# Whole values at the opening of a feed-forward: ScalarE copies out of PSUM in place of VectorE's sums, and a new order on VectorE

## What was changed

- ScalarE copies the whole normed values of the second half's tiles straight from PSUM, channels 0 to 511 into `t1_p` and 512 to 1023 into `t3_f`, after VectorE has read the tile. VectorE's eight `whole` sums are gone. GpSimd makes the sum for `t1_f` and no longer that for `t3_f`.
- TensorE waits for these copies before it turns tiles 6 and 7 into the same banks, and before the first down product.
- ScalarE's first tap and SiLU of unit 0's first half, and VectorE's other taps, move in between the last turned tiles.
- VectorE's order in units 0 to 2 is laid anew: the low parts of `t3` and `t2` stand between the additions of the down products, those of `t1` and `t4` in unit 2. `low_down(0)` and `high_down(0)` come later.

```diff
 GpSimd
-            pool.wait_ge(xl_done, 2 * TT)
+            pool.wait_ge(xw_done, 4)
             for k in range(4):
-                plus(t3_f[:, k, :], b22[0][:, k, :].bitcast(F32), b22[1][:, k, :].bitcast(F32)).then_inc(tdiff_done, 1)
...
                 minus(t3_f[:, k, :], t3_f[:, k, :], t1_p[:, k, :]).then_inc(tdiff_done, 1)
             for k in range(4):
+                plus(t1_f[:, k, :], b11[0][:, k, :].bitcast(F32), b11[1][:, k, :].bitcast(F32)).then_inc(tdiff_done, 1)
...
 ScalarE
+            def whole_tile(t):
+                act.wait_ge(xl_done, TT + t + 1)
+                if t == 4:
+                    act.wait_ge(wo_mm, TT)
+                cols = slice((t - 4) * P, (t - 3) * P)
+                nc.scalar.activation(t1_p[:, :, cols], turned_tile(4, t)[:, 0:4, :], ACT.Copy)
+                nc.scalar.activation(t3_f[:, :, cols], turned_tile(4, t)[:, 4:8, :], ACT.Copy).then_inc(xw_done, 1)
...
             for t in range(TT):
...
                 nc.scalar.activation(actT_h[:, :, t * P:(t + 1) * P], turned_tile(4, t), ACT.Copy).then_inc(xh_done, 1)
...
+                if t > 4:
+                    whole_tile(t - 1)
+                if t == 5:
+                    first_tap(0, 0, (fhalf_mm, 1))
+                if t == 6:
+                    silu(0, 0)
+            whole_tile(TT - 1)
+
-            first_tap(0, 0, (fhalf_mm, 1))
-            silu(0, 0)
             high_block(1, 0)
             high_ff(0, 0)
-            high_down(0)
             high_block(1, 1)
             first_tap(0, 1, (f_mm, 2))
             silu(0, 1)
+            high_down(0)
             high_block(1, 2)
...
 VectorE
             for t in range(TT):
...
+                if t == 6:
+                    other_taps(0, 0)
                 dve.wait_ge(xh_done, TT + t + 1)
...
-            own(xl_done, 2 * TT)
-            for k in range(4):
-                whole(t1_p, b12, k)
-            other_taps(0, 0)
-            for k in range(2):
-                whole(t1_f, b11, k)
+            low_block(1, 0)
             times_up(0, 0, (fhalf_mm, 2))
-            low_block(1, 0)
             low_ff(0, 0)
+            low_block(1, 1)
+            other_taps(0, 1)
             low_down(0)
-            low_block(1, 1)
-            for k in range(2, 4):
-                whole(t1_f, b11, k)
-            other_taps(0, 1)
             low_block(1, 2)
             times_up(0, 1, (fe_done, 1))
             low_block(1, 3)
             low_ff(0, 1)
-            for k in range(4):
-                low_t3(k)
             other_taps(1, 0)
             add_down(0, 0)
+            low_t3(0)
+            low_t3(1)
             add_down(0, 1)
+            low_t3(2)
+            low_t3(3)
             times_up(1, 0, (fhalf_mm, 4))
             add_down(0, 2)
             low_ff(1, 0)
+            add_down(0, 3)
             low_t2(0)
             low_t2(1)
-            add_down(0, 3)
+            add_down(0, 4)
             low_t2(2)
             low_t2(3)
-            add_down(0, 4)
             other_taps(1, 1)
-            low_t1(0)
-            low_t1(1)
             add_down(0, 5)
-            low_t1(2)
-            low_t1(3)
...
 TensorE, turn_normed(t)
+                if t >= 6:
+                    pe.wait_ge(xw_done, t - 5)
 TensorE, down(u, *tiles)
                     if t == 0:
                         pe.wait_ge(wdl_done, u + 1)
+                        if isinstance(u, int) and u == 0:
+                            pe.wait_ge(xw_done, 4)
```

More of the change, by code:

```diff
@@ L459, in build @@
         wdl_done = sem("wdl_done")
-        whole_done = sem("whole_done")
         tdiff_done = sem("tdiff_done")
+        xw_done = sem("xw_done")
         th_done = sem("th_done")
@@ L738, in plus @@
                 return nc.gpsimd.tensor_tensor(out_, a, b, ALU.add)
-            pool.wait_ge(xl_done, 2 * TT)
+            pool.wait_ge(xw_done, 4)
             for k in range(4):
-                plus(t3_f[:, k, :], b22[0][:, k, :].bitcast(F32), b22[1][:, k, :].bitcast(F32)).then_inc(tdiff_done, 1)
-                pool.wait_ge(whole_done, k + 1)
-                pool.wait_ge(tdiff_done, 2 * k + 1)
                 minus(t3_f[:, k, :], t3_f[:, k, :], t1_p[:, k, :]).then_inc(tdiff_done, 1)
             for k in range(4):
-                pool.wait_ge(whole_done, 4 + k + 1)
-                pool.wait_ge(tdiff_done, 2 * k + 2)
+                plus(t1_f[:, k, :], b11[0][:, k, :].bitcast(F32), b11[1][:, k, :].bitcast(F32)).then_inc(tdiff_done, 1)
+            for k in range(4):
+                pool.wait_ge(tdiff_done, 4 + k + 1)
                 plus(t2_f[:, k, :], t3_f[:, k, :], t1_f[:, k, :]).then_inc(tdiff_done, 1)
             for k in range(4):
-                pool.wait_ge(tdiff_done, 8 + k + 1)
                 minus(t1_f[:, k, :], t1_p[:, k, :], t1_f[:, k, :]).then_inc(tdiff_done, 1)
@@ L754, in _ @@
                 plus(t4_f[:, k, :], b21[0][:, k, :].bitcast(F32), b21[1][:, k, :].bitcast(F32)).then_inc(tdiff_done, 1)
-                pool.wait_ge(tdiff_done, 16 + 2 * k + 1)
+            for k in range(4):
+                pool.wait_ge(tdiff_done, 16 + k + 1)
                 minus(t4_f[:, k, :], t4_f[:, k, :], t2_f[:, k, :]).then_inc(tdiff_done, 1)
@@ L1096, in high_t @@
                     nc.scalar.activation(h[:, k, :], f[:, k, :], ACT.Copy).then_inc(th_done, 1)
-            first_tap(0, 0, (fhalf_mm, 1))
-            silu(0, 0)
+            for t in range(TT):
+                if t < 4:
+                    sum_of_squares(4 + t)
+                act.wait_ge(xT_done, TT + t + 1)
+                nc.scalar.activation(actT_h[:, :, t * P:(t + 1) * P], turned_tile(4, t), ACT.Copy).then_inc(xh_done, 1)
+                if t < 4:
+                    root(4 + t, 5 + t, 2 + t)
+                if t > 4:
[5 more added lines that the diff above has]
+            whole_tile(TT - 1)
             high_block(1, 0)
             high_ff(0, 0)
-            high_down(0)
             high_block(1, 1)
@@ L1109, in _ @@
             high_ff(0, 1)
-            high_t(t3_h, t3_f, lambda k: 2 * k + 2)
+            high_t(t3_h, t3_f, lambda k: k + 1)
             first_tap(1, 0, (fhalf_mm, 3))
@@ L1122, in _ @@
             high_down(1)
-            high_t(t4_h, t4_f, lambda k: 16 + 2 * k + 2)
+            high_t(t4_h, t4_f, lambda k: 20 + k + 1)
             def seven(u, last=False):
@@ L1560, in second_norm, with other_taps @@
                         TT + count)
+            def other_taps(u, half):
+                dve.wait_ge(tap_done, u * 2 + (half + 1))
+                at = half * HALF
+                for i, back in enumerate((1, 2)):
+                    lo = at if half else back
+                    if i:
+                        dve.wait_ge(conv_done, u * 4 + (2 * half + 1))
+                    nc.vector.scalar_tensor_tensor(ffc[:, lo:at + HALF], flat[:, lo - back:at + HALF - back], tap(u, 2 - back),
+                                                   ffc[:, lo:at + HALF], ALU.mult, ALU.add).then_inc(conv_done, 1)
             for t in range(4):
@@ L1578, in _ @@
                     second_norm(4 + t, 5 + t, 2 + t)
-            def other_taps(u, half):
-                dve.wait_ge(tap_done, u * 2 + (half + 1))
-                at = half * HALF
[L1583 to L1588, removed]
             def times_up(u, half, ready):
@@ L1612, in add_down @@
                                             ALU.add).then_inc(d_done, 1)
-            def whole(t_, b, k):
-                nc.vector.tensor_tensor(t_[:, k, :], b[0][:, k, :].bitcast(F32), b[1][:, k, :].bitcast(F32),
-                                        ALU.add).then_inc(whole_done, 1)
             def low_t(i, h, l, f, k, last_read):
@@ L1626, in low_t2 @@
             def low_t2(k):
-                low_t(1, t2_h, t2_l, t2_f, k, 16 + 2 * k + 2)
+                low_t(1, t2_h, t2_l, t2_f, k, 20 + k + 1)
             def low_t1(k):
@@ L1632, in low_t4 @@
             def low_t4(k):
-                low_t(3, t4_h, t4_l, t4_f, k, 16 + 2 * k + 2)
-            own(xl_done, 2 * TT)
-            for k in range(4):
-                whole(t1_p, b12, k)
-            other_taps(0, 0)
-            for k in range(2):
-                whole(t1_f, b11, k)
+                low_t(3, t4_h, t4_l, t4_f, k, 20 + k + 1)
+            low_block(1, 0)
             times_up(0, 0, (fhalf_mm, 2))
-            low_block(1, 0)
             low_ff(0, 0)
+            low_block(1, 1)
+            other_taps(0, 1)
             low_down(0)
-            low_block(1, 1)
-            for k in range(2, 4):
-                whole(t1_f, b11, k)
-            other_taps(0, 1)
             low_block(1, 2)
@@ L1679, in _ @@
             low_down(1)
-            for k in range(4):
-                low_t4(k)
             def seven(u, last=False):
@@ L1689, in seven @@
                 low_block(u, 3)
+                if first:
+                    low_t1(0)
+                    low_t1(1)
                 if not first:
@@ L1692, in seven @@
                 low_block(u, 4)
```

(12 more changed lines are left out.)

## What the kernel has to compute

```python
x = x + merged @ w_o[l]
h2 = rms_norm(x, norm2_g[l])
gate, up = jnp.split(h2 @ w_up[l], 2, axis=-1)          # w_up: 1024 x 5632
x = x + (jax.nn.silu(causal_dwconv(gate, conv_ff_w[l])) * up) @ w_down[l]   # three taps along the tokens
```

## The kernel as it stood

| What | Value |
|---|---|
| Median of 3 runs | 2176.52 us (2174.89 to 2179.28) |
| The profiled execution | 2178.09 us, its span 2176.2 us |
| TensorE matmul busy, whole span | 2072.7 us (95%) |
| VectorE busy, whole span | 1201.4 us (55%) |
| 1500 to 1527 us: busy TensorE, VectorE, ScalarE, GpSimd | 17.89, 25.71, 8.79, 25.19 us |
| 1500 to 1527 us: granted TensorE clock | 0.81 |
| 1600 to 1625 us: busy TensorE, VectorE, ScalarE, GpSimd | 25.00, 19.79, 8.89, 5.12 us |
| 1600 to 1625 us: granted TensorE clock | 1.00 |

### One profiled run, no edit

How to read it: one execution, slowest core, us unless ns; L and a number is a source line. 1 busy time by engine, 2 the same in 40 slices (tenths; PEclk the granted TensorE clock), 3 DMA queues, 4 the chain that set the end, 5 groups by cost and what they waited for, 6 DMA issues and landing times.

```text
span 2176.2 us, 28347 instructions
## 1 busy us (share of the span) xinstructions
PE 2072.7 (95%) x9866; PEld 1671.0 (77%) x9866; DVE 1201.4 (55%) x1864; ACT 759.8 (35%) x1198; POOL 248.3 (11%) x210
## 2 busy tenths in 40 slices
PE   4989979799899999999999999997999999999998
PEld 3956659566588888888788888886788888888886
DVE  6647756477422233233632433436877777777777
ACT  4455744466422111121311232323333333333332
POOL 1002230022200000000000000004411111111110
PEclk7979989899999999999999999998999999999999
DMA  6010000000011111121112111311111112112112
GB/s 170 1 39 1 1 17 1 1 1 1 15 53 53 49 48 44 44 77 34 29 54 67 44 34 53 131 58 39 49 53 44 50 56 58 58 39 58 48 58 87
DMA packets 148712, 99.03 MB, mean 46 GB/s; under 512 B 22203, under 2 KB 140173, under 8 KB 148621
## 3 DMA queue, kind: packets, MB, share of 16 engines
q1 hardware_dynamic: 148621, 97.85, 15.8%
HBM read 93.64 MB, written 4.19 MB: 45 GB/s over the span
## 4 chain that ended last, share of the span: by engine, by line
PE 90%; DVE 6%; ACT 2%; issue 2%; POOL 1%; DMA 0%; SPq 0%; DVEq 0%; ACTq 0%; POOLq 0%; PEldq 0%
PE bank L1936 11%; PE bank L1937 11%; PE bank L1938 11%; PE bank L2085 11%; PE bank L2093 6%; PE bank L2095 6%; PE bank L2094 6%; PE bank L2038 4%; PE bank L1838 2%; PE bank L1860 2%; PE bank L1865 2%; PE bank L1881 1%; PE bank L1861 1%; PE bank L1883 1%; PE bank L1882 1%
## 5 line engine op out<-in xcount | busy, mean ns | idle before, releaser
L1936 PE MATMUL bank<-actT_h,ring_h 128*128 128x512 f32 x832 | 325.2, 391 | 4.1 <-DVE ring_l L1346 4.1
L1937 PE MATMUL bank<-actT_l,ring_h 128*128 128x512 f32 x832 | 324.6, 390 | 0.0
L1938 PE MATMUL bank<-actT_h,ring_l 128*128 128x512 f32 x832 | 324.6, 390 | 0.0
L1346 DVE TENSOR_TENSOR ring_l<-raw,ring_h 128x1024 fp32r<-128x1024 f32 x84 | 102.7, 1222 | 339.7 <-ACT ring_h L899 339.5
L1611 DVE TENSOR_TENSOR x<-x,bank 128x1024 f32<-128x1024 f32 x176 | 212.3, 1217 | 40.3 <-PE bank L2085 40.2
L1936 PEld LDWEIGHTS bank<-actT_h,ring_h 128*128 128x128 f32 x832 | 156.8, 188 | 37.2 <-issue 4.5
L1938 PEld LDWEIGHTS bank<-actT_h,ring_l 128*128 128x128 f32 x832 | 156.7, 188 | 32.8
L1937 PEld LDWEIGHTS bank<-actT_l,ring_h 128*128 128x128 f32 x832 | 156.7, 188 | 32.5
L899 ACT ACTIVATE ring_h<-raw 128x1024 fp32r<-128x1024 f32 x84 | 88.6, 1055 | 126.1 <-PE bank L1938 123.2
L2093 PE MATMUL bank<-actT_h,block_h 128*128 128x512 f32 x304 | 120.0, 395 | 12.1 <-DVE ffc L1587 9.1
L869 ACT ACTIVATE pT<-bank 128x512 f32<-128x512 f32 (+1 forms) x148 | 88.1, 595 | 117.7 <-PE bank L1865 114.2
(11 more groups left out here) (331 smaller groups left out, 4221.8 us busy)
## 6 DMA issues: line engine op xcount, KB each, us to landing
raw<-in_w_in SPq DMA_DIRECT2D x60, 512.0 KB, 3.9
raw<-in_w_up SPq DMA_DIRECT2D x44, 512.0 KB, 5.0
wd_raw<-in_w_down SPq DMA_DIRECT2D x22, 512.0 KB, 3.4
raw<-in_w_branch SPq DMA_DIRECT2D x32, 256.0 KB, 2.7
x_in<-in_x SPq DMA_DIRECT2D x8, 512.0 KB, 8.1
raw<-in_w_o SPq DMA_DIRECT2D x8, 512.0 KB, 3.5
x<-in_x SPq DMA_DIRECT2D x8, 512.0 KB, 9.9
out<-x SPq DMA_DIRECT2D x8, 512.0 KB, 3.1
```

The costliest lines, as they stand in the source:

```text
L1346: nc.vector.tensor_tensor(dst, src, hi.bitcast(F32), ALU.subtract).then_inc(pl_done, 1)
L1936: nc.tensor.matmul(o, wh(k), ah[:, k, cols], start=k == 0, stop=False)
L1937: nc.tensor.matmul(o, wh(k), al[:, k, cols], start=False, stop=False)
L1938: ins = nc.tensor.matmul(o, wl(k), ah[:, k, cols], start=False, stop=k == k_tiles - 1)
```

## Timing with the edit

Change in run time: -0.42%.

The changed kernel takes 2168.17 us (median of 7, 2166.88 to 2171.04), against 2177.16 us before on the same chip: ratio 0.9958, 95% interval 0.9949 to 0.9968, that is 9.0 us faster (7.0 to 11.1). The profiled executions have spans of 2176.2 us before and 2165.9 us after.

The account below looks back on a forecast made before the run. VectorE was taken to set the pace at the opening of the feed-forward, with TensorE waiting. 10.9 - 0.4 - 1.4 - 2.0 = 7.1 us off 2176.5 gave 2169.4 us, range 2164 to 2174.

Parts of the forecast that it names:

- The wait of 9.11 us goes, less 0.4 us: TensorE's wait after the first block column goes; VectorE finishes the second half's taps some 0.4 us late.
- The slow restart behind it goes: 24 matmuls after the long wait take 7.21 us, 5.44 at full pace; the 1.8 us lost may go.
- Two low parts of `t3` on VectorE, ahead of the addition that frees a bank: At the down products, before the second bank VectorE empties: 3 us of waiting in place of 1.65.
- the 1.4 given: Amount taken off the gain for the longer wait at the down products, 3 us in place of 1.65.
- Another 2 us of waiting near the end of the second column: Near the second column's end, 2 us more waiting, with each low part beside GpSimd costing VectorE 1.72 us.
- the forecast's four terms: Opening of the feed-forward: 10.9 us gained, less 0.4, 1.4 and 2.0, leaving 7.1 us.
- The strongest way to slower: Copies hold the last turned tiles' banks, clock falls, low parts stall down-product banks: about 2182 us; chance of slower 0.05.

Follow-up runs that it names:

- order alone: VectorE makes the eight sums again, ScalarE's eight copies are gone, GpSimd works as before; otherwise the changed kernel's new order: 2173.46 us, ratio 0.9985.
- relief alone: Changed kernel with ScalarE's copies and no VectorE sums, but ScalarE and VectorE in the order of the kernel before: 2172.34 us, ratio 0.998.

## Looking back

### Why the prediction was nearly right

The main cause: before, VectorE came to the convolution's taps of the second half 9.11 us late, since the sums of high and low parts, and the low part of the down weights, stood in front of them, and TensorE could not begin the second unit. With ScalarE making the copies and the taps moved forward, the wait was 0.48 us, and the kernel 9.0 us faster (2177.16 to 2168.17 us). It takes both halves: with the sums put back on VectorE but the new order kept it was 3.2 us faster than before (95% interval 1.3 to 5.4), with the copies but the old order 4.3 us (2.2 to 6.3). Either half alone brings this first wait down to 1.4 us, so the sums, to which the prediction put the lateness, are not its only cause; without the other half, 3.6 to 5.6 us of waiting for VectorE stand at the down products behind it.

- *The wait of 9.11 us goes, less 0.4 us: right.* Forecast 8.7 us, measured 8.63 (9.11 to 0.48).
- *The slow restart behind it goes: right.* Forecast 1.8 us; the first 24 matmuls of unit 1 took 5.58 us in place of 7.21, 1.63 less.
- *Two low parts of `t3` on VectorE, ahead of the addition that frees a bank, make a wait of 3 us at the down products in place of 1.65: mis-sized, and its price lay elsewhere.* The pair took 3.38 us, close to the forecast's twice 1.72, but the wait was 1.88 us, 0.23 more than before; why it was not 3 us stays open. Not forecast was the low clock after it: the next 18 matmuls took 5.82 us where 4.08 is full pace, 1.7 us; the granted clock was 0.52 over the first six of them. Together 1.9 us, against the 1.4 given. That the wait comes from VectorE's total and not from one bad place is shown by the run with that addition moved ahead of the pair: the wait went on to the next down product, as 3.11 us, and the time was the same within the noise (2168.78 us).
- *Another 2 us of waiting near the end of the second column (unit 1's): wrong.* There was none. VectorE had freed the bank for unit 0's last down product, tile 7, at 1541.38 us, and TensorE came to it at 1542.09. The step that failed is that every low part beside GpSimd costs 1.72 us. That holds in a row; of the four pairs set between additions, three took 2.4 us, about 0.7 + 1.7, so some 3 us less than counted. The run with the addition moved fits this: there four low parts stood in a row and took 6.88 us in place of 5.74, and a wait of 0.74 us did appear at tile 7.

As measured, the forecast's four terms come to 8.6 + 1.6 - 1.9 - 0 = 8.3 us in place of 7.1: the 2 us of the last point were too many, and the other misses, 0.8 us in sum, made up for a part of that. The measured 9.0 us (7.0 to 11.1) can't be told from 8.3. The traced pair shows 10.1 us from the first block matmul behind the turned tiles to the first down product of unit 1: 8.4 of waits, 1.6 of the restart and 1.4 on the blocks between the turned tiles, where the clock was low before and not after, less the 1.7 us of the low clock behind the later wait; that makes 9.7, and the last 0.4 us stay open. The 1.4 us between the tiles stood in no step of the forecast and can't safely be put down to the change. The windows from 1484 to 1489 us, before and then after (the granted clock is the third value from the end):

```profile
1484.00:1489.00 5.00, 4.50 (x14) 3.50 (x15) 4.55 (x10) 1.11 (x2) 0.00 (x0) 0.69 0.47 118
```

```profile
1484.00:1489.00 5.00, 4.79 (x25) 4.03 (x26) 4.54 (x10) 1.93 (x3) 0.00 (x0) 1.00 0.41 99
```

In both TensorE had waited for the same 3.02 us just before, and in both the first copy was still to come when the clock fell or held (the slow matmuls before begin at 1486.05; the first copy after, at 1489.11). With the sums back on VectorE the clock was low there too (0.86 from 1475 to 1500 us); in the two other runs, with the copies in the old order and with one addition moved, it was not (1.00 in both). So it fell in the two kernels without copies, yet ahead of the place of the first copy. One profile of each kernel leaves open whether that is chance.

The strongest way to slower that was named, the turned tiles held up by the copies, did not come: TensorE shows no wait on them, and the granted clock was 1.00 from 1475 to 1500 us.

### What to carry to other kernels

Where an engine paced a stretch here, most of the wait that order alone took away came back at the next things it fed: relief alone was worth 4.3 us, order alone 3.2, both together 9.0. Which half was worth more, and whether the two together gave more than their sum, lies within the noise. So count the pacing engine's work up to each of its deadlines, not only up to the one that shows. A value that was just split into parts may be taken whole while it still lies in PSUM, by an engine that has time there: here a copy took 0.6 us on ScalarE, and each of the first four sums that it replaced some 1.45 us on VectorE.

### What the runs showed of the hardware

VectorE's low parts of `t3`, each an instruction that reads two tensors from SBUF, took 1.72 us each in a row beside GpSimd; two of `t1` without it took 0.64 us each. The additions, which read one of their two tensors from PSUM, took 1.21 us in both cases. The replaced sums show it too: in the kernel before, four took 5.78 us beside GpSimd, and two 1.28 us while GpSimd mostly stood waiting for them:

```profile
1517.21 1.28 DVE L1615 TENSOR_TENSOR t_f<-actT_h,actT_l 128x512 f32<-128x512 f32 x2
1517.97 2.88 POOL L738 TENSOR_TENSOR t_f<-t_f 128x512 f32<-128x512 f32 x2 [1.23 <-DVE t_f L1615]
```

Set behind an addition that reads PSUM, the first low part often ran in 0.7 us and only the second in 1.8: three of four pairs took 2.4 us and one 3.4 in the changed kernel, and the same three and one (2.37, 2.37, 2.38 and 3.46 us) with the sums put back. With one addition moved out from between the first two pairs, their four low parts went from 5.74 to 6.88 us. So the order of a list changed the cost of its members, here by 1.1 us. What makes the first low part quick in some pairs and not in others stays open.

The Trainium skill, "SBUF — State Buffer", section "Who interferes with whom", says that a VectorE instruction with two SBUF inputs contends with a GpSimd instruction that reads SBUF, and that one with at most one SBUF input, outside VectorE's two-port modes, doesn't. The trace agrees: 1.72 against 0.64 us for the low parts, 1.21 us either way for the additions. The section also says that the shared ports are an exclusive lock and that the order of issue decides who blocks; a first low part of 0.7 us and a second of 1.8 fit that, but no run here isolates it.

What a wait of TensorE cost in clock behind it did not follow from its length, in one trace of each kernel. Behind 1.65 us (before) and 3.11 us (addition moved) the granted clock was 1.00, and the waits cost hardly anything more. Behind 1.88 us (changed) it was 0.52 and cost 1.7 us. Behind 2.85 us (sums back) it was 0.50 and cost 1.4 us, as six matmuls took 2.73 us and not 1.36. Behind 3.28 us (copies, old order) it was 0.50 and cost at least 2.6 us, as twelve took 5.29 us and not 2.72.
